# Row copies in convolution order, three step orders moved, and the second loads of x on another queue

### What is the reference?

```python
# even layer (i = 0): one input projection, split in seven
a_bg, a_cg, a_x, a_z, b_val, b_gate, b_z = _split(proj, EVEN_SPLITS)
conv_a, nb_a = _causal_dwconv(buf_a[j], a_cg * a_x, conv_a_w[j])      # width 3
y_a = a_bg * conv_a * jax.nn.silu(a_z)
glu = b_val * jax.nn.sigmoid(b_gate)
conv_b, nb_b = _causal_dwconv(buf_b[j], glu, conv_b_w[j])             # width 31
y_b = jax.nn.silu(_layernorm(conv_b + conv_b_bias[j], ...)) * jax.nn.silu(b_z)
out = jnp.einsum('bte,ed->btd', jnp.concatenate([y_a, y_b], axis=-1), w_out_even[j])
h = h + out
# every layer: h = h + (p[i] @ ple_proj[i]) * sigmoid(h @ ple_gate[i]); layer 1 is a pooling mixer; a last RMSNorm
```

### What was edited?

- `in_turn`: the row copies are taken out of SyncE's list and put back in the order in which TensorE's list has the convolutions, none earlier than planned before.
- The second loads of x of tiles 2 and 3 leave SyncE's list; GpSimd issues them ahead of weight pieces 12 and 14 of the second pass (numbered from 0), each after the wait for the stores of the tile that had the buffer.
- In every tile the last step pair is turned round: `az` 3 now comes before `bg` 3. In tile 1 `ax` 3 comes before `lnsum`.
- The last product `ya` of block 3 is planned right behind `ya0` of that block.
- ScalarE's load of the function table for the last norm is planned 3 units earlier.

```diff
--- before.py
+++ after.py
@@ -173,9 +173,12 @@
         p.behind[t, rest[0]] = e + 16 * f
     elif name == "bg":
         p.behind[t, rest[0]] = 4 * f + p.put("DVE", max(e, p.behind[t, rest[0]]), "ya0", t, *rest)
+        if rest[0] == 3:
+            p.put("DVE", p.behind[t, 3], "ya", t, 3)
     elif name == "az":
         p.put("ACT", e, "sza", t, *rest)
-        p.put("DVE", max(e + 3 * f, p.behind[t, rest[0]]), "ya", t, *rest)
+        if rest[0] < 3:
+            p.put("DVE", max(e + 3 * f, p.behind[t, rest[0]]), "ya", t, *rest)
         if t in (3, S) and rest[0] == 3:
             p.put("SP", e + 50, "kept", t)
     elif name == "lnsum":
@@ -243,6 +246,9 @@
          ("g", t, 2), ("conv", t, 0), ("z", t, 2), ("bg", t, 0), ("az", t, 0), ("conv", t, 1), ("v", t, 3), ("g", t, 3), ("z", t, 3),
          ("cg", t, 1), ("ax", t, 1), ("conv", t, 2), ("bg", t, 1), ("az", t, 1), ("cg", t, 2), ("ax", t, 2), ("conv", t, 3), ("bg", t, 2),
          ("az", t, 2), ("cg", t, 3), ("lnsum", t), ("ax", t, 3), ("bg", t, 3), ("az", t, 3)]
+    if t == 1:
+        c[29], c[30] = c[30], c[29]
+    c[31], c[32] = c[32], c[31]
     return c
 
 
@@ -288,8 +294,7 @@
             staggered(p, even_steps(a), [even_steps(b)[4:]], LAG0, extra)
         else:
             extra = {3: [lambda: total(p, 1, 2, summed(1, 2)), lambda: root(p, ((1, 2),), 1, 12)],
-                     12: [lambda: p.put("ACT", p.now, "store", 1, 0), lambda: p.put("ACT", p.now + 8, "store", 1, 1)],
-                     16: [lambda: p.put("SP", p.now, "again", 2)], 34: [lambda: p.put("SP", p.now, "again", 3)]}
+                     12: [lambda: p.put("ACT", p.now, "store", 1, 0), lambda: p.put("ACT", p.now + 8, "store", 1, 1)]}
             staggered(p, even_steps(a), [even_steps(b), even_steps(S)], LAG2, extra)
 
         if ph == 0:
@@ -311,12 +316,24 @@
             between(p, a, b, 1)
         gates(p, a, b, 1)
     total(p, 3, 2, summed(3, 2))
-    p.put("ACT", p.now - 5, "logexp")
+    p.put("ACT", p.now - 8, "logexp")
     root(p, ((3, 2),), 14, 3, False, False)
     p.put("SP", p.now + 40, "tails")
     for part in (0, 2, 3):
         p.put("SP", p.now + 60 + 12 * part, "store", 3, part)
+    in_turn(p)
     return p
+
+
+def in_turn(p):
+
+    at = {item[1:]: when for when, _, item in p.items["SP"] if item[0] == "shift"}
+    p.items["SP"] = [row for row in p.items["SP"] if row[2][0] != "shift"]
+    then = 0.0
+    for when, _, item in sorted(p.items["PE"]):
+        if item[0] == "conv":
+            then = max(then + 0.1, at[item[1:]])
+            p.put("SP", then, "shift", *item[1:])
 
 
 def between(p, a, b, l):
@@ -1153,6 +1170,10 @@
             src = (pp[l, t] if t < S else psm[l]).rearrange("p (k t) -> p k t", k=2)
             pool.dma_start(out=pT[su(t)][:, :, 0:T(t)], in_=src).then_inc(*up(f"pin{su(t)}", (t, l), 16))
 
+        def again(t):
+            pool.wait_ge(*past(f"yst{su(t)}", t - 2))
+            pool.dma_start(out=h[su(t)][:].rearrange("p k t -> p (k t)"), in_=xp[t]).then_inc(*up(f"again{t}", t, 16))
+
         weights(0)
         pool.wait_ge(*past("x01", 0))
         weights(1)
@@ -1165,6 +1186,8 @@
                         embedding(t, l)
             if n == 16:
                 pool.dma_start(out=glu_s[:].rearrange("p j r t -> p (j r t)"), in_=stb).then_inc(*up("stb", 0, 16))
+            if n in (NP + 12, NP + 14):
+                again(2 if n == NP + 12 else 3)
             weights(n)
 
 
@@ -1183,10 +1206,6 @@
 
         def store(t, half):
             store_by(sp, t, half)
-
-        def again(t):
-            sp.wait_ge(*past(f"yst{su(t)}", t - 2))
-            sp.dma_start(out=h[su(t)][:].rearrange("p k t -> p (k t)"), in_=xp[t]).then_inc(*up(f"again{t}", t, 16))
 
         def rows_(t, m):
 
@@ -1229,7 +1248,7 @@
             sp.wait_ge(*past("keep", (3, 7)))
             sp.dma_start(out=np_p, in_=tails[:].rearrange("p m t -> p (m t)")).then_inc(*up("onp", 0, 16))
 
-        stages = {"shift": shift, "tails": tails_, "store": store, "again": again, "rows": rows_, "kept": kept, "samples": samples, "old": old}
+        stages = {"shift": shift, "tails": tails_, "store": store, "rows": rows_, "kept": kept, "samples": samples, "old": old}
         for t in range(2):
             for k in range(4):
                 load_x(sp, t, k)
```

### What does the profiler show before the change?

One profiled execution on the slowest core, in us unless ns is written; L12 is line 12 of the kernel. 1 busy time (PEld: TensorE's weight loads), 2 busy tenths in 40 slices (PEclk: granted clock), 3 DMA queues, 4 the chain that ended last, 5 costly groups with the idle time before them and its releaser, 6 DMA issues.

```text
span 707.4 us, 14506 instructions; the slowest of 8 cores (699.2 to 707.4 us)
## 1 busy us (share of the span) xinstructions
PE 658.2 (93%) x4060; PEld 321.4 (45%) x4060; DVE 463.6 (66%) x865; ACT 335.3 (47%) x586; POOL 50.1 (7%) x97
## 2 busy tenths in 40 slices
PE   1899999899999999999998999689999999999992
PEld 0344444344444444444445554345544455455440
DVE  2884558955677684578646447795577758855676
ACT  2623335764663325578423235364566533235573
POOL 0110010000000110001000010000001001010000
PEclk9999999999999999999999999899999999999997
DMA  8899599525261539846879699672605455471005
GB/s 192 174 202 186 117 192 159 89 35 86 47 104 31 96 75 198 139 138 101 223 121 244 125 165 228 161 98 49 108 13 90 85 112 107 91 120 32 1 31 241
DMA packets 44219, 85.05 MB, mean 120 GB/s; under 512 B 6112, under 2 KB 29152, under 8 KB 42720
## 3 DMA queue, kind: packets, MB, share of 16 engines
q0 software_dynamic: 13392, 45.85, 40.7%
q1 hardware_dynamic: 29312, 29.15, 16.5%
q10 hardware_dynamic: 1440, 9.12, 3.9%
HBM read 107.56 MB, written 11.86 MB: 169 GB/s over the span
## 4 chain that ended last, share of the span: by engine, by line
PE 73%; DMA 9%; SPq 5%; DVE 5%; issue 4%; ACT 2%; DVEq 1%; ACTq 0%
PE bank L542 21%; PE bank L645 16%; PE bank L654 15%; PE bank L670 6%; SPq L1182 5%; PE bank L660 4%; DMA h<-xp 3%; PE bank L552 3%; PE bank L633 2%; PE bank L600 2%; DMA np_s<-wide_s 2%; DMA Z<-glu 2%; PE bank L693 1%; DMA Z<-glu_s 1%; DMA wide_s<-stp 1%
## 5 line engine op out<-in xcount | busy, mean ns | idle before, releaser
L542 PE MATMUL bank<-rows,wring 128*128 128x512 bf16 (+1 forms) x1248 | 240.8, 349 | 1.5 <-DVE glu L933 1.4
L542 PEld LDWEIGHTS bank<-rows,wring 128*128 128x128 bf16 x1248 | 111.4, 98 | 121.4 <-issue 8.5
L654 PE MATMUL bank<-rows,wring 128*128 128x512 bf16 (+1 forms) x640 | 130.5, 347 | 0.0
L645 PE MATMUL bank<-rows,wring 128*128 128x512 bf16 (+1 forms) x640 | 122.5, 350 | 2.7 <-DVE dt L992 2.7
L654 PEld LDWEIGHTS bank<-rows,wring 128*128 128x128 bf16 x640 | 58.4, 98 | 62.7
L1146 POOL DMA_DIRECT2D wring<-wts x82 | 44.1, 540 | 590.8 <-PE bank L542 232.9
L645 PEld LDWEIGHTS bank<-rows,wring 128*128 128x128 bf16 x640 | 57.2, 99 | 61.0 <-issue 5.3
L1037 DVE TENSOR_TENSOR h<-bank,h 128x512 f32<-128x512 f32 (+1 forms) x80 | 47.4, 610 | 53.7 <-PE bank L645 50.4
L724 ACT ACTIVATE stat<-h 128x512 bf16<-128x512 f32 (+1 forms) x104 | 56.2, 552 | 47.9 <-DVE h L1049 34.9
L807 ACT ACTIVATE rows<-h 128x512 bf16<-128x512 f32 (+1 forms) x80 | 43.3, 562 | 52.2 <-DVE h L1037 51.3
L1043 DVE SCALAR_TENSOR_TENSOR at<-at,bank 128x512 f32<-128x512 f32 (+1 forms) x80 | 48.5, 606 | 28.8 <-ACT at L812 27.2
(11 more groups left out here) (100 smaller groups left out, 592.5 us busy)
## 6 DMA issues: line engine op xcount, KB each, us to landing
wring<-wts POOLq DMA_DIRECT2D x82, 512.0 KB, 7.9
Z<-glu SPq DMA_DIRECT2D x128, 67.0 KB, 6.0
h<-xp SPq DMA_DIRECT2D x8, 512.0 KB, 18.6
wide<-xp ACTq DMA_DIRECT2D x2, 2048.0 KB, 10.9
y_p<-h ACTq DMA_DIRECT2D x4, 1024.0 KB, 12.2
h<-xp SPq DMA_DIRECT2D x2, 2048.0 KB, 14.1
y_p<-h SPq DMA_DIRECT2D x3, 1024.0 KB, 4.1
Z<-glu_s SPq DMA_DIRECT2D x32, 75.2 KB, 6.2
```

Source lines behind the costliest of these rows:

```text
L542: mm = pe.matmul(b[:, 0:T(t)], lhsT=wt(t, chunk, k), rhs=src[:, k, 0:T(t)], start=(k == 0), stop=(k == 7))
L645: mm = pe.matmul(b[:, 0:T(t)], lhsT=wt(t, chunk, k), rhs=yc(t)[:, k, 0:T(t)], start=(k == 0), stop=(k == 7))
L654: mm = pe.matmul(b[:, 0:T(t)], lhsT=wt(t, (f"gate{l}", oc), k), rhs=hb(t)[:, k, 0:T(t)], start=(k == 0), stop=(k == 7))
```

### What were the times without the change?

| | |
|---|---|
| median of 3 runs | 706.1 us (704.97 to 762.99) |
| the profiled execution's own time | 708.99 us |
| its span on the slowest core, core 0 | 707.4 us (other cores 699.2 to 705.0) |
| PE busy | 658.2 us (93%) |
| DVE busy | 463.6 us (66%) |
| ACT busy | 335.3 us (47%) |
| mean granted TensorE clock, core 0 | 0.984 of full speed |
| a weight piece, 1 MB read and written as 512 KB | 7.9 us from issue to landing (median of 82) |
| a second load of x, 2 MB | 14.1 us from issue to landing (median of 2) |
| a row copy for the convolution, one DMA of 67 KB | 6.0 us from issue to landing (median of 128) |

### What was predicted before the run?

TensorE, busy for 93% of the span, was taken to bound the kernel. Copy waits, clock, turned steps and the loads' new place summed as 706.1 - 7 - 1 - 1 + 1, about 698 us, range 690 to 707 us.

### What happened to the run time?

The edit cost 1.0% of the run time.

The changed kernel takes 712.98 us (median of 4, 712.42 to 713.50). Against the kernel before on the same chip the ratio is 1.0104, with a 95% interval of 1.0089 to 1.0119: it is about 1% slower.

What follows compares the result with a forecast made beforehand.

Steps and rivals of the forecast that it cites:

- the price of the loads' new place: Stretch from 330 to 400 us, DMA share already 0.85: the moved loads lose some of the gain, 1 us given back.
- The strongest rival: Second pass: loads, 14.1 us each to land, delay weight pieces and row copies; new 14 us wait against 9 saved, about 711 us.
- The gain of 7 us from SyncE's queue: Second pass, even layer: moving both loads and reordering copies wins back 7 of 9.5 us that convolutions wait for row copies.
- The 1 us of clock: Second pass, even layer, crowded stretch with TensorE's clock at 0.88: the change wins about 1 us of clock.
- The 1 us from the turned steps: Head of the output projection: turned order saves about 1 us of the 2.7 us wait for the last gate product's bank.

### Why was the prediction wrong?

The forecast was 698 us, a gain of 1%; measured were 712.98 us, a loss of 1% (ratio 1.0104, interval 1.0089 to 1.0119).

**The main cause.** The change moved the two second loads of x, 2 MB each, from SyncE's queue at 418 and 441 us to GpSimd's queue at 370 and 391 us. With the loads put back and all else of the change kept, the kernel took 704.14 us (ratio 0.9973). In the changed kernel the loads start 1 to 10 us ahead of row copies that TensorE needs next. Those copies then landed 10.6 us after issue in the median, against 5.1 us with the loads put back, and one convolution waited 9.7 us (9.1 to 10.1 us on seven of the eight cores). With the loads cut to an eighth of their bytes at the same places the time was 706.10 us, so most of it is the bytes. That the place matters, and not the queue alone, other runs show:

- Later on GpSimd's queue, so that on six cores a load starts in the midst of eight copies: 716.14 us, with a longest wait of 5.7 to 13.3 us on those six cores and of 3.5 us at most on the other two.
- Early on SyncE's queue, about 1 us ahead of copies: 713.38 us, with a wait of 7.6 to 9.9 us on every core.
- On GpSimd's queue behind landed copies: a ratio of 1.0011 and no wait over 4.4 us.
- Only the first load early, the second behind landed copies: a ratio of 1.0034 and no wait over 4.6 us.

In the kernel before, the second load stood behind the last copy of the pass.

**The step that failed** is the price of the loads' new place. The prediction gave back 1 us because the stretch from 330 to 400 us "already has a DMA share of 0.85"; it measured 8.8 us (712.98 against 704.14 us with the loads put back). The loads also came 47 and 46 us earlier on core 2, and not 20 to 45, each just ahead of copies. A mean share over 70 us said nothing about who is waiting when. What had to be asked is which copies are issued beside each load or within 10 us behind it, and how soon TensorE needs them. On core 2 TensorE was ready for the convolution of the sample tile's block 1 at 396.2 us, 5 us after its last copy was issued (390.8 us): there was no room for any delay.

**The strongest rival**, 711 us, had the loads hold up the weight pieces and the row copies. It named the right stage ("row copies that wait now behind their neighbours reach TensorE later in the crowded stretch") and was off by 2 us, in part by luck: it priced a new wait at the 14 us that a load takes to land and took 9 us of old waits off, where the longest wait came out at 9.7 us and the waits for copies on core 2 rose from 8.1 to 13.6 us. Its other half did not happen: on core 2 of the changed kernel TensorE waits for no weight piece in the second pass. The range, 690 to 707 us, left that rival out.

**The gain of 7 us from SyncE's queue** was sized from core 0, whose longest wait for copies was 6.8 us. On the seven other cores of the same trace the longest was 2.4 to 3.9 us and the sum 5.9 to 8.1 us. Core 0 was the slowest core, with that wait on it, and so not a fair sample. Its cause was misread too. The prediction blamed the load at 418.13 us for the eight copies "behind it" that took 10.10 us to issue. Between them stand eight others that went out in 5.55 us, and the load landed at 433.1 us, 3 us into the slow ones. The kernel before, SyncE's queue, core 0 and then core 2:

```profile
424.65 5.55 SPq L1182 DMA_DIRECT2D Z<-glu_s  x8
```

```profile
424.66 6.16 SPq L1182 DMA_DIRECT2D Z<-glu_s  x8
430.96 5.18 SPq L1182 DMA_DIRECT2D Z<-glu  x8
```

On all seven other cores, with the load in the same place, the same eight copies were issued in 5.2 to 6.0 us. So the load at its old place does not by itself explain that wait; what does on core 0 stays open. Nor did smaller loads bring the gain: with the loads early and cut to an eighth of their bytes the kernel took 706.10 us (ratio 0.9990), no less than with whole loads at their old place, 704.14 us (0.9973).

**The 1 us of clock** came out with the other sign. TensorE's mean granted clock on core 2 was 0.67 between 400 and 420 us, after it had stood idle for 11 us in two waits; a mean of 0.67 of full speed says that it spent part of the stretch at 1.2 and part at 2.4 GHz; 32 convolution matmuls took 1.90 us instead of 1.06 and the 16 projection matmuls behind them 3.89 us instead of 2.34, together 2.4 us.

**The 1 us from the turned steps** at the head of the output projection did not come. With only the turned steps, the earlier product and the earlier table load, each core still waited 3.2 us there; before, core 2 waited 2.7 and then 0.5 us. VectorE is the limit there, as the prediction said. Those steps brought 1.5 us elsewhere on core 2, in the first pass, where TensorE had waited 1.2 and 0.7 us for the layer-norm sums; in all the kernel with them alone had a ratio of 0.9987.

**The order of the copies** seems to help a little. Without it, beside the early loads, the ratio was 1.0185 (1.0117 to 1.0254) instead of 1.0104 (1.0089 to 1.0119), but in the profiled execution the slowest core owed 11.35 us to one wait in the first pass that no other core had; the median of the eight cores' spans was 711.8 against 708.7 us. With the loads on SyncE's queue the ratio is 0.9973 (0.9961 to 0.9984) in the new order and 0.9987 (0.9977 to 0.9996) in the old, and those intervals overlap.

**On the two queues.** The Trainium skill, "DMA: Bandwidth & Descriptors", section "Issuing engines are not separate DMA queues", says that DMAs of any issuing engine run on the same 16 DMA engines and interleave. The trace agrees: a load on GpSimd's queue delayed copies on SyncE's by several us. The same page, section "Queues, rings and completion order", says that a DMA engine takes turns between its queues packet by packet. The DMA view of the changed kernel from 330 to 480 us has the packets, MB and share of both queues (q0 is GpSimd's, q1 SyncE's):

```profile
q0 software_dynamic: 2919, 12.81, 45.3%
q1 hardware_dynamic: 15035, 7.22, 26.3%
```

That is 4.4 KB a packet on one and 0.48 KB on the other (12.81 MB / 2919 and 7.22 MB / 15035). By that rule, if these packets are the ones that take turns, a stream of the small ones would give way nine to one in bytes while both queues are full; that is an estimate from the page's rule and these two sizes. No run here isolates it: the copies were late on the load's own queue too.

### What carries over to other kernels?

A large transfer that nobody waits for still delays the small ones that somebody does; place it by what is in flight beside it and how soon that is used, best behind the transfers that the bounding engine needs next, even if that is late. On another engine's queue it can also delay copies that were issued shortly ahead of it (1.0 us ahead: landed after 13.2 us, against 3.9 to 4.5 us for those ahead of that one). Before a wait is priced, read it on all cores: the slowest core of one execution may be slowest by an accident of that very wait, as it was twice here.

### What did the runs show that was not expected?

- A load that starts 4 us after the first of eight copies, on another queue, held up the last three of them: they landed 11.9 to 16.9 us after issue, and TensorE, which needs all eight, waited 9.61 us. A load at 416.05 us, behind the same copies on their own queue, cost the convolution that used them nothing.
- A load of 256 KB between weight pieces took 13.2 us (the first) and 9.0 us (the second) to land, against 18.9 and 14.8 us for 2 MB in the same places: in such a stretch an eighth of the bytes is not an eighth of the time.
- On seven of eight cores two early loads cost one long wait and not two: 9.7 and 1.7 us on core 2. Core 5 had two, of 5.7 and 5.6 us. The reading that TensorE, late by the first, gave the next copies time to land is an inference.
